# Tiles 2 and 3 of a delta-rule walk, moved into steps between the expert gathers

## The edit

Only tiles 0 and 1 (`HT = 2`) are walked in the delta-rule stage. What tiles 2 and 3 need is spilled to DRAM there, and each of the two tiles is walked, one group of four heads after the other, by steps in the expert stage; their operands are loaded back between the gathers. As before DVE adds the chains' products straight from PSUM. The list of late steps becomes a list of slots, up to two or three steps in one; the products of w_out, w_mq and w_mo are packed closer (up to two full-width or three half-width products a slot, where one and two stood before); PE does the second slot of a batch after the batch's expert products instead of ahead of them, and DVE and ACT do their slots at shifted places.

```diff
+HT = 2
+NL = NT - HT
 def walk(unit, slip):
-        for t in range(NT):
+        for t in range(HT):
...
         # delta-rule stage, SyncE
+            for t in range(HT, NT):
+                spill = dram[f"tile_spill{t - HT}"]
+                kept = [v[:, :, P * t:P * (t + 1)] for v in (m.r, m.kk, m.aa, m.k, m.bon, m.gg)]
+                kept.append(m.mt[:, :, 2 * t:2 * t + 2, :].rearrange("p f c k -> p f (c k)"))
+                for i, v in enumerate(kept):
+                    sp.dma_start(spill[:, RW * i:RW * (i + 1)].rearrange("p (f k) -> p f k", f=NF),
+                                 v).then_inc(S["tile_out"], 16)
+                for i, v in enumerate((m.vt, m.at_, m.bt, m.kt)):
+                    sp.dma_start(spill[:, RW * (7 + i):RW * (8 + i)], v[:, t, :]).then_inc(S["tile_out"], 16)
+            sp.wait_ge(S["state"], 2 * HT + 1)
+            sp.dma_start(dram["state_spill"], ...).then_inc(S["tile_out"], 16)
+            sp.wait_ge(S["tile_out"], 16 * (11 * NL + 1))
...
 def late_steps():
+    steps = [[] for _ in range(2 * BATCHES * TURNOVER)]
...
+    c = 4
+    for j in range(NL):
+        for q in range(2):
+            put(c, "scores", (j, q))
+            put(c + 1, "masks", (j, q))
+            put(c + 3, "turn", (j, q))
+            put(c + 4, "w1", (j, q))
+            for level in range(1, LEVELS):
+                put(c + 1 + 3 * level, "join", (j, q, level))
+                put(c + 2 + 3 * level, "grow", (j, q, level))
+            put(c + 19, "solve", (j, q))
+            put(c + 20, "apply", (j, q))
+            c += 22
+        a = c - 2
+        for at, name, arg in ((3, "state", (j, 0)), (5, "state", (j, 1)), (7, "out", j), (9, "lnsq", j), (10, "lnvar", j),
+                              (12, "lnroot", j), (13, "lnscale", j), (15, "lnturn", (j, 0)), (16, "lnturn", (j, 1)),
+                              (16, "lnout", j), (19, "reload", j)):
+            put(a + at, name, arg)
...
+    at = products(a + 11, "wo", 0, 8, 1)
+    at = products(max(at, a + 19), "wo", 8, 16, (2, 1))
...
+    at = products(at + 5, "mq", 0, 64, 3)
...
+        at = products(at, "mo", 8 * i, 8 * i + 8, (2, 1))
...
         # expert stage, GpSimd, behind the two gathers of a batch
+                    for x, level in joins.get(BATCHES * n + b, ()):
+                        pool.wait_ge(S["r_xt0"], x + 1)
+                        if level > 2:
+                            pool.wait_ge(S["r_y_ps"], 5 * x + level - 2)
+                        pool.tensor_tensor(late.bl[level % 2], late.g[:, :, AB, :], spread(m.lvl[level], 1, 4),
+                                           ALU.mult).then_inc(S["r_bl"], 1)
...
         # TensorE
-                    for i in (2 * s, 2 * s + 1):
-                        if i < len(steps):
-                            step(*steps[i])
+                    for name, arg in steps[2 * s] if 2 * s < len(steps) else ():
+                        step(name, arg)
                     experts(n, b)
+                    for name, arg in steps[2 * s + 1] if 2 * s + 1 < len(steps) else ():
+                        step(name, arg)
...
         # ScalarE
-                    for i in (2 * g - 1, 2 * g):
+                    for i in (2 * g, 2 * g + 1):
...
         # VectorE
+                elif name == "grow":
+                    if level < LEVELS - 1:
+                        dve.wait_ge(S["r_x_ps"], 5 * x + level + 1)
+                        dve.tensor_tensor(late.x, late.x, four(B2), ALU.add).then_inc(S["r_x"], 1)
...
-                        i = 2 * g - 1 + c % GATHERS
+                        i = 2 * g - 2 + c % GATHERS
```

More of the change, by code:

```diff
@@ L266, in __init__, with late_w1_alpha @@
         assert c + 3072 <= COLS
+        late.r_kk = [at(1792, 2, RW), at(b[12], 2, RW)]
+        late.r = [at(1792, NF, P), at(b[12], NF, P)]
+        late.aa, late.k, late.bon, late.gg = (at(2816 + RW * i, NF, P) for i in range(4))
+        late.mt, late.dd = at(4864, NF, 2, HD), at(5376, NF, 2, HD)
+        late.r_kk_aak, late.bon_gg, late.tok = at(2816, 2 * RW), at(3840, 2 * RW), at(b[3], 4 * RW)
+        late.vt, late.at_, late.bt, late.kt = (at(b[3] + RW * i, RW) for i in range(4))
+        late.g = at(f2, 4, 4, P)
+        late.bl = [at(f2 + 2048 + 512 * i, 4, P) for i in range(2)]
+        late.x, late.xt, late.y = (at(f2 + 3072 + 512 * i, 4, P) for i in range(3))
+        late.w1 = at(f2 + 4608, 4, HD)
+        assert f2 + 4864 == base
+        late.state = at(c, 2 * NL + 1, NF, HD)
+        late.oi = at(c + 1280, RW)
+        late.ob, late.sq = at(c + 1792, HEADS, HD), at(c + 2304, HEADS, HD)
+        def late_w1_alpha(q, i):
+            lo, hi = f2 + 4608 + HD * i, b[3] + RW + HD * (4 * q + i)
+            return arena[:, lo:2 * hi - lo].rearrange("p (a x) -> p a x", a=2)[:, :, 0:HD]
+        late.w1_alpha = late_w1_alpha
 class Late:
@@ L681, in _ @@
             sp.dma_start(dram["vm_spill"], m.vm0.rearrange("p a b -> p (a b)")).then_inc(S["spill"], 16)
+            sp.wait_ge(S["tok_a"], 2 * NT)
+            sp.wait_ge(S["tok_d"], 2 * NT)
+            sp.wait_ge(S["lora_out"], 3 * NF)
+            sp.wait_ge(S["state"], 1)
+            for t in range(HT, NT):
[8 more added lines that the diff above has]
+            sp.wait_ge(S["state"], 2 * HT + 1)
+            sp.dma_start(dram["state_spill"], m.state[:, 2 * HT, :, :].rearrange("p f k -> p (f k)")).then_inc(S["tile_out"], 16)
+            sp.wait_ge(S["tile_out"], 16 * (11 * NL + 1))
         @block.tensor
@@ new lines, in put, with products @@
+    def put(at, name, arg):
+        steps[at].append((name, arg))
+    def products(at, name, first, last, per):
+        while first < last:
+            upto = min(first + (per if isinstance(per, int) else per[at % 2]), last)
+            put(at, name, (first, upto))
+            first = upto
+            at += 1
+        return at
+    c = 4
[16 more added lines that the diff above has]
+            put(a + at, name, arg)
@@ new lines, in normed @@
+    def normed(at, r, out):
+        put(at + 1, "square", 2 * r)
+        put(at + 2, "square", 2 * r + 1)
+        put(at + 3, "var", r)
+        put(at + 5, "root", r)
+        put(at + 6, out, 0)
+        put(at + 7, out, 1)
+        return at + 8
+    at = products(a + 11, "wo", 0, 8, 1)
+    put(a + 21, "addwo", 0)
+    at = products(max(at, a + 19), "wo", 8, 16, (2, 1))
+    put(at, "addwo", 1)
+    at = products(at + 1, "wo", 16, 24, (2, 1))
+    put(at, "addwo", 2)
+    at = products(at, "wo", 24, 32, (2, 1))
@@ new lines, in late_steps @@
+    put(at - 1, "addwo", 3)
+    at = normed(at, 0, "xn")
+    for g in range(4):
+        put(at + g, "mT", g)
+    at = products(at + 5, "mq", 0, 64, 3)
+    for h, keys, exps, probs, turn, vals in ((0, 0, 3, 4, 6, 7), (1, 2, 5, 6, 8, 9), (2, 9, 12, 13, 15, 16),
+                                             (3, 11, 14, 15, 17, 18)):
+        put(at + keys, "keys", 2 * h)
+        put(at + keys + 1, "keys", 2 * h + 1)
+        put(at + exps, "exps", h)
+        put(at + probs, "probs", h)
+        put(at + turn, "pturn", h)
+        put(at + vals, "vals", 2 * h)
+        put(at + vals + 1, "vals", 2 * h + 1)
@@ new lines, in late_steps, with late_joins @@
+    at += 21
+    for i in range(4):
+        at = products(at, "mo", 8 * i, 8 * i + 8, (2, 1))
+        put(at - (i == 3), "addmo", i)
+    at = normed(at, 1, "htok")
+    for g in range(4):
+        put(at + g, "tT", g)
+    return steps[:at + 4]
+def late_joins(steps):
+    joins = {}
+    for i, slot in enumerate(steps):
+        for name, arg in slot:
+            if name == "join" and arg[2] > 1:
+                j, q, level = arg
+                joins.setdefault(i // 2 + 2, []).append((2 * j + q, level))
+    return joins
@@ L1536, in block_peer @@
     steps = late_steps()
+    joins = late_joins(steps)
     ss, rstd = m.stat[:, 68:72], m.stat[:, 72:76]
@@ L1554, in turned_tile, with rows, cols, of_chunk @@
         return dst[:, 4 * (g % 2):4 * (g % 2) + 4, P * (g // 2):P * (g // 2 + 1)]
+    def rows(h):
+        return slice(HD * (h % 2), HD * (h % 2 + 1))
+    def cols(h):
+        return slice(HD * h, HD * (h + 1))
+    def of_chunk(c):
+        return slice(CH * c, CH * (c + 1))
+    def heads(q):
+        return range(4 * q, 4 * q + 4)
+    def four(bank):
+        return ps[:, bank, :].rearrange("p (a b) -> p a b", a=4)
+    RB, AB, RK, AK = range(4)
+    B0, B1, B2 = LATE_BANK, LATE_BANK + 1, LATE_BANK + 2
     with nc.Block() as block:
@@ L1567, in late_slab, with tile_part @@
                     else:
-                        sp.wait_ge(S["m_mo_ps"], 2 * (k - 8) + 2)
+                        sp.wait_ge(S["m_mo_ps"], (k - 8) // 2 * 4 + 3 + k % 2)
                 src = dram[("w_out", "w_mq", "w_mo")[n // 4]]
                 sp.dma_start(late.slab[n % 2], src[:, 2048 * (n % 4):2048 * (n % 4 + 1)]).then_inc(S[f"m_slab{n % 2}"], 16)
+            def tile_part(j, sem, dst, first, last):
```

(175 more changed lines are left out.)

238 lines of the change are left out of this document (225 added, 13 removed).

## What the kernel has to compute

```python
h = rmsnorm(x, g_mix); proj = h @ w_in
ya = rwkv7_group(...)     # 8 heads of 64: per token state = state*decay + sa*(kk*a) + v*k, out = state @ r
yb = swa_group(...)       # windowed attention
x += concat([ya, yb]) @ w_out
x += mem_xattn(rmsnorm(x, g_mem), rmsnorm(mem, g_memkv), w_mq, w_mkv, w_mo)   # 4 heads, 256 memory tokens
x += peer(rmsnorm(x, g_ffn), w_pq, sub_keys, expert_u, expert_v)
      # per token 8 heads x top 16 of 16384 experts: gelu(t . u[idx]) * gate, times v[idx], summed
out = rmsnorm(x, g_final)
```

## Baseline

| what | value |
|---|---|
| median of 3 runs | 2041.97 us (2038.38 to 2043.37) |
| profiled execution: its own time / its span | 2040.55 us / 2038.8 us |
| PE, DVE, ACT, POOL busy | 1446.7, 1263.2, 587.7, 870.4 us |
| gathers (q0): packets, MB, share | 73728, 536.90 MB, 64.2% |
| other DMA (q1): packets, MB, share | 17600, 86.53 MB, 11.6% |
| share of the chain that ended last | DMA 38%, PE 10%, DVE 10%, POOL 5% |
| granted TensorE clock, mean | 0.853 |

### Profiler output for the unedited kernel

The page is one execution under the profiler, slowest core; times in us unless marked ns, Lnnn a source line. Parts: engine busy times, 40 slices in busy tenths (PEclk is TensorE's granted clock), DMA queues, the critical chain, the costliest instruction groups (busy, mean ns, idle before and its releaser), DMA issues.

```text
span 2038.8 us, 20889 instructions
## 1 busy us (share of the span) xinstructions
PE 1446.7 (71%) x7172; PEld 763.2 (37%) x7172; DVE 1263.2 (62%) x2758; ACT 587.7 (29%) x1412; POOL 870.4 (43%) x657
## 2 busy tenths in 40 slices
PE   7998868887775876887787555766666666675564
PEld 6776758775653222443322211222122222221110
DVE  2333954443234767767877577587777777777764
ACT  5335423333421223224313222122222222222212
POOL 4221522223411444445444345445554554555552
PEclk9998979888896898988898777888888888788767
DMA  5111410002518999999999999999999999999996
GB/s 206 63 62 54 151 44 1 2 1 94 196 51 320 421 421 420 421 418 403 410 421 412 354 410 422 415 412 412 411 421 418 410 414 411 421 413 410 418 412 281
DMA packets 91434, 624.77 MB, mean 306 GB/s; under 512 B 10400, under 2 KB 11424, under 8 KB 19392
## 3 DMA queue, kind: packets, MB, share of 16 engines
q0 software_dynamic: 73728, 536.90, 64.2%
q1 hardware_dynamic: 17600, 86.53, 11.6%
HBM read 613.95 MB, written 5.24 MB: 304 GB/s over the span
## 4 chain that ended last, share of the span: by engine, by line
DMA 38%; PE 10%; DVE 10%; POOL 5%; issue 3%; ACT 2%; DVEq 1%; POOLq 0%; ACTq 0%
DMA arena<-experts,arena 38%; PE ps L1704 9%; DVE arena L2080 6%; POOL arena L1645 5%; ACT arena L1921 1%; PE ps L1666 1%; DVE arena L2006 1%; DVEq L1947 1%; ACT arena L1914 0%; DVE arena L1980 0%; DVE arena L1982 0%; DVE arena L1983 0%; PE ps L1720 0%; POOL arena L1651 0%; DVE arena L1952 0%
## 5 line engine op out<-in xcount | busy, mean ns | idle before, releaser
L1704 PE MATMUL ps<-arena 128*64 128x512 f32 x2048 | 660.8, 779 | 421.3 <-ACT arena L1921 357.3
L1645 POOL DMA_INDIRECT arena<-experts,arena x512 | 603.6, 1179 | 737.9 <-PE ps L1704 607.3
L2080 DVE CUSTOM_DVE_ANT_0 arena<-arena 128x1024 f32<-128x1024 f32 x512 | 649.7, 1280 | 341.9 <-DMA arena<-experts,arena 333.7
L1704 PEld LDWEIGHTS ps<-arena 128*64 128x64 f32 x2048 | 153.4, 164 | 800.2 <-ACT arena L1921 580.1
L1914 ACT ACTIVATE arena<-arena 128x2 f32<-128x2 f32 x256 | 52.2, 204 | 978.9 <-DVE arena L2080 978.7
L1666 PE MATMUL ps<-arena 128*128 128x256 f32 x512 | 168.0, 446 | 4.9 <-PEq L280 4.9
L1921 ACT ACTIVATE arena<-arena 128x64 f32<-128x64 f32 x512 | 150.2, 340 | 8.4
L1666 PEld LDWEIGHTS ps<-arena 128*128 128x128 f32 x512 | 93.8, 209 | 148.7 <-issue 141.1
L993 POOL TENSOR_TENSOR arena<-arena 128x512 f32<-128x512 f32 x40 | 56.2, 1412 | 146.0 <-DVE arena L1063 123.8
L347 POOL TENSOR_TENSOR w_lo<-slab,w_hi_mem 128x2048 fp32r<-128x2048 f32 x11 | 50.3, 4577 | 101.8 <-ACT w_hi_mem L338 101.8
L347 POOL TENSOR_TENSOR w_lo<-slab,w_hi_mix 128x2048 fp32r<-128x2048 f32 (+1 forms) x10 | 46.5, 4645 | 89.3 <-ACT w_hi_mix L338 89.2
(11 more groups left out here) (322 smaller groups left out, 2170.7 us busy)
## 6 DMA issues: line engine op xcount, KB each, us to landing
arena<-w_pq SPq DMA_DIRECT2D x32, 512.0 KB, 8.1
slab<-w_in SPq DMA_DIRECT2D x9, 1024.0 KB, 4.8
arena<-experts,arena POOLq DMA_INDIRECT x512, 13.3
slab<-w_mk SPq DMA_DIRECT2D x4, 1024.0 KB, 4.8
slab<-w_mv SPq DMA_DIRECT2D x4, 1024.0 KB, 4.7
slab<-w_out SPq DMA_DIRECT2D x4, 1024.0 KB, 4.8
slab<-w_mq SPq DMA_DIRECT2D x4, 1024.0 KB, 4.7
slab<-w_mo SPq DMA_DIRECT2D x4, 1024.0 KB, 4.7
```

The costliest lines, as they stand in the source:

```text
L1645: pool.indirect_dma_start(m.ring[g % slots], None, dram["experts"], bass.IndirectOffsetOnAxis(ap=m.idx[n % 2][:, c:c + 1], axis=0)).then_i ...
L1704: last = pe.matmul(ps[W * j:W * (j + 1), ACC + half, :], m.spot[b % 2][:, i, :], m.ring[(TOPK * n + GATHERS * b + i) % slots][:, D + 512 * ...
L2080: last = dve.tensor_tensor_reduce(u, u, m.hrep[t][c % ROWS], 1.0, 0.0, ALU.mult, ALU.add, m.dot[n % 2][:, c:c + 1])
```

## On the chip

The kernel now needs 4.0% less time.

| | before | after |
|---|---|---|
| median, us | 2042.47 (2038.38 to 2043.37, 4 runs) | 1962.05 (1955.99 to 1962.73, 4 runs) |
| profiled execution: own time / span | 2040.55 / 2038.8 | 1961.38 / 1959.6 |
| PE, DVE busy, us | 1446.7, 1263.2 | 1414.3, 1268.2 |
| q1 (all DMA but the gathers), MB | 86.53 | 97.28 |
| first gather issued, us | 641.8 | 540.7 |

The ratio is 0.9603 (95% interval 0.958 to 0.9627): 80 us faster. The last two rows of the table hold the balance: the expert stage begins 101 us earlier and lasts 22 us longer. They come from two groups of instructions; here are the gathers and the additions of a unit's sum, before and then after (names, count, shortest/median/longest ns, first and last start in us).

What follows compares the result with a forecast made beforehand. The prediction took the walk as bound by a chain between engines and the expert stage by the DMA gathers: 2042 - 98 + 13 + 25 = 1982 us, 1978 likeliest as some waits may hide, between 1948 and 2015.

Steps and rivals of the forecast that it cites:

- The removal: Delta-rule stage: walking two tiles instead of four takes two 50 us periods out where nothing else runs, about 98 us.
- The spills hide: Delta-rule stage: the spills have the whole walk of tiles 0 and 1 to land in; no time added for them.
- The bytes: Expert stage: the change reads some 5.4 MB more, at 416 GB/s, adding 13 us.
- The engine time between gathers: Expert stage: walk steps and closer-packed late products make engines exceed some batches of two gathers; 25 us for both.
- the walk's batches lose some 5%: Expert stage: the batches with delta-rule steps, 22 per tile, lose some 5% to waits between engines.
- about 30 such batches lose up to 0.5 us each: Expert stage, stretches of w_out, w_mq and w_mo: packed products take PE 5 us and more per batch.
- a batch of 5 us: Expert stage: a batch of two gathers lasts 5 us, the time against which PE and DVE work was set.
- The other side: Expert stage: PE and DVE overrun all 110 late-step batches by 0.8 us, 88 us; about 2045 us total; slower: chance 0.05.
- The sum: Whole kernel: 2042 - 98 + 13 + 25 = 1982 us, before allowing for hidden waits.
- the ring: Expert stage: the eight-deep ring may hide some of the waits, making 1978 us likeliest instead of 1982.

## Afterwards

### Why the prediction was right, and what was mis-sized

**The main cause** of the 80 us is that two of four tiles left a stage in which nothing overlaps them, for one whose length is set by DMA. A tile of the walk takes 50 us as a chain from engine to engine, PE busy for 41 of them, with DMA at 2 GB/s. With two tiles not walked at all the kernel took 1939.5 us, 102 us less than before; walking them between the gathers gives 22.5 us of that back, 1962.05 us.

**The removal** was forecast at 98 us, two tile periods. Right: the first gather comes 98.1 us earlier where two tiles are just dropped and 101.1 us earlier after the change, and counted from a transfer just ahead of the walk it is 99.4 and 99.7 us. The spills hide, as forecast: they land during the walk of tile 0 (from 261 us), and tile 1 begins at 311 us with DMA at 2 GB/s.

**The bytes** were forecast at 13 us, 5.4 MB at 416 GB/s. The two traces have 5 MB more between the first gather and the fourteenth unit (12 us), and leaving out the reloads, with the other loads back in their old places, took 14 us off. The size is right, the path was longer than the forecast had it: a part of the reloads lands ahead of the first gather, where DMA is half idle, and pushes out weight slabs and keys that used to land there. With the reloads left out and nothing in their place the kernel without walk steps gained only 7.6 us, for the 3.1 MB that had gone between the gathers; the old places of five loads, by which 2.8 MB more landed ahead of the first gather, gave the other 6.6. The Trainium skill, "DMA: Bandwidth & Descriptors", section "Rules for kernel authors", says that DMAs issued from several engines share the same 16 DMA engines and that spreading them gains no bandwidth. The traces agree: loads from SyncE's queue cost the gathers of GpSimd's queue their time, 3.1 MB in 7.6 us and 2.8 MB in 6.6 us, and the joint rate stays near 420 GB/s.

**The engine time between gathers** was forecast at 25 us, and this is the step that was mis-sized: walk steps and packing together cost 8 us. The part for the walk steps ("the walk's batches lose some 5%", some 10 us) measured 8 us: with these steps alone left out the kernel took 1954.0 us in place of 1962.05. The loss lies in the first six units, where DVE is busy 87% of the time (241.8 of 278.3 us; the forecast had 4.7 of 5 us, 94%), and it isn't an even one. It falls in three dips of the DMA rate, to 378, 289 and 356 GB/s over 10 us each, after additions of a unit's sum for which PE had waited 2.4 to 3.1 us behind DVE; that the wait starts the dip is read from the order of events, no run tests it alone. The other part, the packed products of w_out, w_mq and w_mo ("about 30 such batches lose up to 0.5 us each", 15 us), measured nothing: with the new packing, two tiles walked and the old places of the loads the kernel took 1939.8 us, with the old packing 1939.5 us. The error was in the budget. The forecast set 5 us and more of PE work against a batch of 5 us, the time of two gathers alone. But in these units the same DMA engines bring in slabs of weights, too: of the 263 MB of the first fourteen units the gathers are 235, and these units of eight batches took 640 us before, 5.7 us a batch. DVE's share of 72% was put on 5 us for the same reason; it is 4.1 us of 5.7 (455.1 us in 112 batches). Against 5.7 us the packed products fit. Windows of the kernel after in the stretch of w_mq show it, PE busy for 43.6 of 50 us at the higher level of the clock (0.99 of 2.4 GHz) and DMA at full rate (columns: us; PE, PEld, DVE, ACT and POOL busy, each with its instructions; granted clock, DMA share, GB/s):

```profile
940.70:990.70 50.00, 43.55 (x200) 25.21 (x198) 33.84 (x77) 13.70 (x40) 22.85 (x20) 0.99 1.01 420
990.70:1040.70 50.00, 38.38 (x164) 19.86 (x160) 36.03 (x84) 18.86 (x46) 22.29 (x18) 0.93 1.01 421
```

**The other side**, engines beyond the gathers' pace in all 110 batches with late steps at 0.8 us each, 88 us, didn't come: the expert stage grew by 21.6 us in all. The walk's stalls are single ones behind DVE's long jobs at a unit's boundary; outside them DMA kept its full rate in the first 280 us of the expert stage.

**The sum** was 1982 us, from which 4 were taken off for waits that the ring may hide: 1978, 16 us above the 1962.05 measured. Of the 20 us between the sum and the measurement 17 are the engine time (25 forecast, 8 measured) and 4 the removal (102 us by the totals, 98 forecast), less 1 for the bytes (14 for 13). The allowance of 4 us pointed the right way, but it was no measure of what hid.

### What to carry to other kernels

A stage that waits from engine to engine can be hidden under one that DMA sets, and its price there is the bytes it adds plus the stalls where its steps meet long jobs of another engine; here 14 and 8 us for 102 us hidden. Measure the budget between transfers from the stage itself (its length by the number of batches) and not from the transfers you think of. And look at the stretch ahead of the first transfer: it is free for loads, and what a change puts there pushes other loads into the paid time.

### What the runs showed of the hardware

With a single core running, DMA moved 420 to 424 GB/s, nearly all of it HBM reads, in windows of 20 to 50 us in which the gathers didn't stall, at a DMA share of 1.01 or 1.02. The Trainium skill, "DMA: Bandwidth & Descriptors", section "Where 436 GB/s comes from", gives 435 GB/s as the ceiling of the path into SBUF, and some 358 GB/s as the HBM's side for one core of two, which it says binds; it also names a transfer of 16 MB at 425 GB/s. Here the measurement decides: 421 GB/s is above the second and near the other two.

The spills, written in pieces of 512 bytes for seven of eleven parts, moved 116 GB/s at a DMA share of 0.38, which is 305 GB/s per full share, against 421 / 1.01 = 417 for the gathers. Whether the short pieces or the direction makes the difference no run parts. They cost nothing that can be measured: with the spills, but no reloads and no late walk steps, the kernel took 1939.8 us, without them 1939.5, and the walk has little else for the DMA engines (share 0.01 where no spill runs).

Adding the walk steps raised the clock that PE was granted, and part of the walk's work was paid by that. Over the first 280 us of the expert stage the mean granted clock, a mix of the levels 1.2 and 2.4 GHz, was 0.77 without the walk steps, with PE busy for 170.5 us, and 0.91 with them, with PE busy for 215.9 us. The same 384 products of the experts took 103.4 us in the kernel after and 127.2 us without the walk steps, by windows of their line alone (us; PE and PEld busy; granted clock, DMA share, GB/s):

```profile
540.70:820.70 280.00, 103.39 (x384) 24.99 (x384) 0.91 0.99 406
539.50:819.50 280.00, 127.15 (x384) 28.51 (x384) 0.77 1.01 418
```

So 1075 more instructions raised PE's busy time by 45 us, where in the delta-rule stage two tiles, 1168 instructions, kept PE busy for 82 us.
